# A hybrid decoder layer on eight cores: from one pass with streamed weights to two phases with resident weights

### What does this kernel compute?

```python
def reference(x, ...):                     # per batch element, float32
    u = rmsnorm(x, norm_mix_w)
    proj = u @ w_in                        # 1024 -> 2816
    hq, hf, hi, hg, att = split(proj)      # 4 x 512, and 768
    f = lb + (1 - lb) * sigmoid(hf)
    o_hg = hgrn2_chunkwise(hq * 128**-0.5, 1 - f, hi, log(f))   # state 4 x 128 x 128
    o_hg = rmsnorm(o_hg, hg_norm_w) * silu(hg)
    o_att = sliding_window_attention_with_sinks(att + b_attn)   # 8 heads, 2 kv heads, window 128
    h = x + concat(o_hg, o_att) @ w_out    # 1024 -> 1024
    v = rmsnorm(h, norm_ffn_w)
    gate = causal_depthwise_conv(v @ w_gate, conv_w, conv_b)    # 1024 -> 2816, 3 taps
    h = h + (silu(gate) * (v @ w_up)) @ w_down
    return rmsnorm(h, final_norm_w)
```

### What was edited?

The kernel makes two passes over all tokens. Phase 1 is the norm, in-projection, mixer and out-projection of all eight tiles, with w_in and w_out in SBUF from the start; x + mix is stored to a device tensor `h_mid`. Phase 2 is the second norm, the MLP and the final norm, with w_gate, w_up and w_down in SBUF. The phase 2 weights are cast straight into places of SBUF that phase 1 lets go of, some from the last tile's in-projection on, some behind its last steps (`WB_AFTER`); twelve of the first tile's 22 gate and up chunks stand among the last mixer's steps. In phase 1 the products between the mixer's steps are those of the next tile's in-projection and of the out-projection. In both phases the normed rows are turned by a transposing DMA on the sync queue. The residual is read again for the out-projection's addition, and h twice in phase 2. The attention mask moves from a VectorE product to `affine_select` on GpSimd; parts of the gate arithmetic also move to GpSimd, and the scan takes both operands at once without a mask.

```diff
-IN_PROJ = "g0 g1 g2 g3 f0 v0 f1 ak aq0 k0 v1 aq1 q0 f2 k1 v2 q1 f3 av ..."
-MIXER = "s0 x21 a30 t0 F2 p2 x30 d2 F1 a31 o0 s1 t1 F2 ..."       # F: down products
+# f g j q v ak av: in-projection of tile t+1; n c: norm of tile t+2; y: out-projection
+PERIOD = """
+s0 a00 f0
+u0 yp0
+a01 x00 yp1
+o0 b0 x01 zp v0
+p0 f1
+...
+x31 u3 n2 j1
+p3 c2 ak
+o3 d3 j2
+n3 y20
+r3 y21
+c3 z2 w5 j3
+av
+m3
+g0 g1 g2 g3
+"""
+PAIRS = ((0, 1), (2, 5), (6, 7))
+BANK_A, BANK_H1, BANK_H2, BANK_O = (3, 4), 5, 6, 7
 ...
+WB_AFTER = {   # when a phase 2 weight tile's place is free
+    ("g", 0): ("proj", "f", 7, 1), ("u", 0): ("proj", "q", 7, 1), ...
+    ("g", 7): ("pv1", 7, 3), ("u", 7): ("pv1", 7, 3),
+    ("g", 8): ("o", 7, 3), ("u", 8): ("o", 7, 3), ("g", 9): ("o", 7, 3), ("u", 9): ("o", 7, 3),
+    ("g", 10): ("rg", 7, 3), ("u", 10): ("rg", 7, 3),
+    ("d", 0): ("o", 7, 3), ("d", 1): ("sbf", 7, 3), ("d", 2): ("mixa", 7, 3), ...
+    ("d", 3): ("ho", 7, 3, 1), ("d", 4): ("ho", 7, 3, 1), ("d", 6): ("ho", 7, 3, 1), ...
+}
 def banks_of(piece, dense):
+    if kind in DENSE:                       # phase 1: every dense product, out too
+        return [(dense % 3, (end,) + key)]
 ...
 # TensorE: gone
-                if kind == "norm_b":
-                    for c in range(KC):
-                        ins = eng.transpose(out=pv[:, c, :], in_=ub[:, c * P:(c + 1) * P], identity=ident[:])
-                    ins.then_inc(sems["tr"], 1)
 # ScalarE: gone
-                elif kind == "norm_b":
-                    act(out=(vT if k else uT)[:, :, s * P:(s + 1) * P], in_=pv, func=AF.Copy).then_inc(sems["uT"], 1)
 # sync queue
-                elif kind == "w":            # reload of a slot from the scratch copy
-                        eng.dma_start(out=wsl[j % NW][:, 0:a * b], in_=scr_d[...])
-                elif kind == "wb":           # copy to the scratch
-                    eng.dma_start(out=scr_d[...], in_=wsl[j % NW][:, 0:a * b])
+                if kind == "xl":
+                    if n >= 4:
+                        line.wait_ge(*ev("ubf", *norm_key(n - 2 if n >= 6 else n - 4)))
+                    if k == 1:
+                        line.wait_ge(*dma("hst", t, s))
+                    signal(eng.dma_start(out=norm_in(*key)[:], in_=(h_d if k else x_d)[r0:r0 + P, :]), piece)
+                elif kind == "nt":
+                    if k == 0 and t >= 2:
+                        line.wait_ge(*ev("proj", "g", t - 2, 3))
+                    elif k == 1:
+                        line.wait_ge(*(ev("up", t - 1, NFC - 1) if t else ev("proj", "g", NST - 2, 3)))
+                    line.wait_ge(*ev("ubf", *key))
+                    signal(eng.dma_start_transpose(out=turned_in(k, t)[:, :, s * P:(s + 1) * P], in_=ubf[i % 2][:]), piece)
+                elif kind == "hst":
+                    signal(eng.dma_start(out=h_d[r0:r0 + P, :], in_=xr[(4 * t + s) % 3][:]), piece)
+                elif kind in ("xr", "hr"):   # residual x for phase 1, h for phase 2
+                    signal(eng.dma_start(out=xr[...][:], in_=(x_d or h_d)[r0:r0 + P, :]), piece)
 # GpSimd
+                elif kind == "wb":
+                    line.wait_ge(*ev(*WB_AFTER[key]))
+                    eng.dma_start(out=wbt[key][:], in_=w_src[m][:, o:o + n].rearrange(...)).then_inc(s_wb[key], 16)
+                elif kind == "ax":
+                        eng.affine_select(out=pt, in_=pt, pattern=[[0, 4], [1, P]], compare_op=ALU.is_ge, fill=0.0, ...)
```

More of the change, by code:

```diff
@@ L77 @@
-DOWN_TILES = [(4, 0), (4, 4), (4, 8), (4, 12), (4, 16), (2, 20)]
+IN_ORDER = (0, 8, 9, 1, 6, 7, 4, 5, 10, 2, 3)
+IN_TILE = {"f": 0, "g": 2, "j": 4, "q": 6}
+CHUNKS_EARLY = 12
+PERIOD = """
[4 more added lines that the diff above has]
+p0 f1
+r0 e0 v1
+d0 w2 b1 q0
+m0 a10 v2
+s1 f2
+u1 a11 x10 e1 y00
+o1 b2 x11 y01
+p1 z0 q1
+r1 d1 f3
+a20 w3 e2 n0 v3
+s2 m1 b3 q2
+u2 a21 x20 c0 y10
+o2 x21 e3 y11
+p2 z1 n1 q3
+fx d2 a30 c1 w4 r2
+a31 x30 s3 m2 j0
+x31 u3 n2 j1
[3 more added lines that the diff above has]
+r3 y21
@@ new lines @@
+c3 z2 w5 j3
[3 more added lines that the diff above has]
+"""
+LAST = """
+s0 a00 yp0
+u0 a01 x00 yp1
+zp G0
+o0 x01 U0
+p0 G1
+r0 V0 U1
+d0 V1 w2 m0 G2
+S0 S1 K0 a10 s1 U2
+u1 K1 G3
+a11 x10 V2 U3
+o1 x11 V3 G4
+p1 S2 S3 K2 U4
+r1 d1 K3 G5
+a20 V4 m1 U5
+s2 V5 G6
+S4 S5 K4 u2 a21 x20 U6
+o2 x21 K5 G7
+p2 V6 U7
+r2 d2 V7 G8
+S6 S7 K6 a30 m2 U8
+s3 K7 G9
+a31 x30 V8 U9
+o3 x31 V9 G10
+S8 S9 K8 p3 U10
+r3 d3 K9 V10 G11
+U11 V11
+m3 y00 y01 z0 S10 S11 K10 K11 w3
+y10 y11 z1
+y20 y21 z2
+y30 y31 z3
+"""
+FIRST = """
+f0 f1 b0 v0 n0 v1 b1 e0 f2 c0 v2 e1 f3 n1 b2 v3 q0 c1 e2 b3 q1 n2 q2 e3 c2 q3 fx n3 j0 c3 j1 j2 j3 ak av g0 g1 g2 g3
@@ L80 @@
+"""
 SIGNALS = {
-    "norm_a": ("sqr", "var", "rstd"),
-    "norm_c": ("ubf",),
-    "norm_b": ("tr", "uT"),
+    "na": ("sqr", "var", "rstd"),
+    "nc": ("ubf",),
     "final": ("fsq", "fvar", "frstd"),
     "final_c": ("fin",),
+    "f": ("proj", "fA", "fC"),
+    "b": ("zs", "fD", "md", "sub", "kx"),
+    "e": ("kt", "eb"),
+    "fx": ("fe", "lc", "fx"),
     "g": ("proj", "gsil"),
[L87 to L90, removed]
@@ L109 @@
+    "ak": ("proj", "akc", "ak"),
+    "av": ("proj", "vcar", "av"),
+    "h1": ("sc", "z1", "sp", "sbf"),
+    "h2": ("kv", "st"),
+    "h3": ("o", "sq"),
+    "h7": ("ss", "lnr", "rs"),
+    "h9": ("rg", "mixa"),
+    "a1": ("asc0", "asc1", "ex0", "ex1"),
     "ax": ("pm0", "pm1"),
@@ L111 @@
     "a4": ("dn0", "dn1", "dr", "oa0", "oa1"),
-    "acar": ("akc", "vcar"),
+    "out": ("ho", "hadd"),
+    "gate": ("gt", "gh", "gb", "gc", "ca"),
+    "up": ("up",),
+    "conv": ("cv1", "cv2"),
+    "silu": ("sl",),
+    "prod": ("act",),
     "down": ("dn",),
     "down_ev": ("dadd",),
[L115 to L121, removed]
-}
-WITH_TILE = ("g", "f", "aq", "q", "hi", "ak", "av", "down", "ffn_pe")
-PAIRS = ((2, 3), (4, 5), (6, 7))
+}
+DENSE = ("f", "g", "j", "q", "v", "ak", "av", "out")
+PAIRS = ((0, 1), (2, 5), (6, 7))
+BANK_A = (3, 4)
+BANK_H1 = 5
+BANK_H2 = 6
+BANK_O = 7
 class Line:
@@ L138, in wait_ge, with norm_key, norm_no @@
             self.got[sem.name] = n
-def root_on_pool(piece):
-    return piece[0] == "norm_a" and piece[1] == 0 and piece[2] > 0
+def norm_key(n):
+    return (0, n // 4, n % 4) if n < 32 else (1, (n - 32) // 4, n % 4)
+def norm_no(k, t, s):
+    return 32 * k + 4 * t + s
 def make_plan():
[L148 to L200, removed]
-        else:
[L202 to L209, removed]
-            for nh in range(2):
[L211 to L277, removed]
-    for s in range(NSUB + 1):
-        if s < NSUB:
-            add(("norm_a", 0, 0, s))
-            add(("norm_c", 0, 0, s))
-        if s > 0:
-            add(("norm_b", 0, 0, s - 1))
-        add(("ask", (0, 2, 2, 4, NW)[s]))
-    add(("nw", 1))
-    for st in range(NST):
-        in_proj(st, IN_PROJ)
-        if st == 0:
-            add(("nw", 2))
-        mixer(st, MIXER if st else MIXER_FIRST)
-        ffn(st)
-    for _ in down_gen(NST - 1):
-        pass
-    steps.extend(left)
-    plan = []
-    uses = {j: sum(1 for i in range(j) if wseq[i] == wid) for j, wid in enumerate(wseq)}
-    asked, free = 0, 0
-    finished = set()
-    copied = set()
-    for piece in steps:
-        upto = asked
-        if piece[0] == "ask":
-            upto = piece[1]
-        elif piece[0] == "done":
-            finished.add(piece[1])
-            while free in finished:
-                free += 1
-            upto = min(len(wseq), free + NW)
-        else:
-            plan.append(piece)
-            if piece[0] in WITH_TILE:
-                for j in (piece[-1], piece[-1] + 1) if piece[0] in ("hi", "ffn_pe") else (piece[-1],):
-                    if j not in copied and uses[j] == copy_at(*wseq[j]):
-                        copied.add(j)
-                        plan.append(("wb", j))
-        while asked < upto:
-            plan.append(("w", asked))
-            asked += 1
-    return plan, wseq, uses
@@ L324, in o_bank, with norm @@
-def o_bank(st, s):
-    return 6 - 2 * (s % 2)
-def a_bank(st, s, kvh):
-    return 6 - 2 * (s % 2) + kvh
+    plan = []
+    add = plan.append
+    def norm(kind, n):
+        key = norm_key(n)
+        if kind == "n":
+            add(("na",) + key)
+        else:
+            add(("nc",) + key)
+            add(("nt",) + key)
+            if n < 2:
+                add(("xl",) + norm_key(n + 4))
+            elif n in (2, 3):
+                add(("xr", 0, n - 2))
+            elif n + 2 < 64:
+                add(("xl",) + norm_key(n + 2))
@@ new lines, in out, with store, load_residual, tokens @@
+    def out(t, s, nh):
+        add(("out", t, s, nh))
+    def store(t, s):
+        add(("hst", t, s))
+    def load_residual(k):
+        if k < 32:
+            add(("xr", k // 4, k % 4))
+    def tokens(text, t):
+        for tok in text.split():
+            kind, n = tok[0], int(tok[1]) if tok[1:2].isdigit() else 0
+            nxt = t + 1
+            if tok in ("ak", "av", "fx"):
+                add((tok, nxt))
```

(221 more changed lines are left out.)

987 lines of the change are left out of this document (464 added, 523 removed), and 20 rows, old and new, of tables (FREED, WB_AFTER, place, wb_place).

### What did one profiled run look like?

How to read it: one execution, slowest core, us unless ns; L and a number is a source line. 1 busy time by engine, 2 the same in 40 slices (tenths; PEclk the granted TensorE clock), 3 DMA queues, 4 the chain that set the end, 5 groups by cost and what they waited for, 6 DMA issues and landing times.

```text
span 1618.4 us, 27107 instructions; the slowest of 8 cores (1592.4 to 1618.4 us)
## 1 busy us (share of the span) xinstructions
PE 1481.5 (92%) x8278; PEld 697.6 (43%) x8278; DVE 916.8 (57%) x1518; ACT 726.2 (45%) x1300; POOL 329.0 (20%) x690
## 2 busy tenths in 40 slices
PE   4657997979997999899999999999999999899998
PEld 2323443434444444454444444444444444444443
DVE  2443655726655375574657557564657656564652
ACT  5433454514463344653455445644456434544321
POOL 2101530104400043002420034001420035000320
PEclk9968998989999999999999999999999999999999
DMA  9995978999766896468746684557645685357656
GB/s 193 194 143 136 179 180 135 161 229 230 219 132 155 260 269 173 114 180 250 228 144 182 187 267 143 150 157 240 222 144 154 187 268 158 113 164 222 184 161 239
DMA packets 117467, 301.26 MB, mean 186 GB/s; under 512 B 43984, under 2 KB 44112, under 8 KB 117328
## 3 DMA queue, kind: packets, MB, share of 16 engines
q1 hardware_dynamic: 105520, 257.59, 54.4%
q0 software_dynamic: 11808, 41.95, 17.1%
HBM read 293.20 MB, written 39.85 MB: 206 GB/s over the span
## 4 chain that ended last, share of the span: by engine, by line
PE 76%; DMA 14%; DVE 5%; issue 3%; ACT 1%; SPq 1%; POOL 0%; DVEq 0%; ACTq 0%; POOLq 0%
PE ps L688 35%; PE ps L668 15%; PE ps L579 11%; PE ps L677 6%; DMA wscr<-wsl 4%; PE ps L594 4%; DMA wsl<-w_in 3%; DMA mixT<-oatt 2%; DMA wsl<-w_down 2%; DMA wsl<-wscr 2%; PE ps L569 2%; PE ps L644 1%; DVE R L863 1%; DMA xt<-x 1%; DVE oatt L920 1%
## 5 line engine op out<-in xcount | busy, mean ns | idle before, releaser
L688 PE MATMUL ps<-vT,wsl 128*128 128x512 bf16 x2816 | 618.0, 380 | 3.3 <-ACT vT L735 1.5
L688 PEld LDWEIGHTS ps<-vT,wsl 128*128 128x128 bf16 x2816 | 274.1, 98 | 333.3 <-issue 11.8
L668 PE MATMUL ps<-wsl,actT 128*128 128x512 bf16 x1408 | 331.9, 383 | 20.6 <-DMA wsl<-w_down 11.8
L579 PE MATMUL ps<-uT,wsl 128*128 128x512 bf16 x1088 | 249.3, 388 | 13.2 <-DMA wsl<-w_in 6.4
L962 DVE SCALAR_TENSOR_TENSOR R<-R,csts 128x512 f32<-128x512 f32 x176 | 132.3, 751 | 206.3 <-POOL R L1049 206.1
L820 ACT ACTIVATE R<-ps 128x512 f32<-128x512 f32 x176 | 105.2, 598 | 268.0 <-PE ps L688 267.7
L668 PEld LDWEIGHTS ps<-wsl,actT 128*128 128x128 bf16 x1408 | 133.6, 98 | 177.9 <-issue 36.8
L1046 POOL COPY carry<-R 128x2 f32<-128x2 f32 x176 | 58.6, 333 | 624.4 <-ACT R L820 620.4
L579 PEld LDWEIGHTS ps<-uT,wsl 128*128 128x128 bf16 x1088 | 106.1, 99 | 147.7 <-issue 30.8
L1049 POOL TENSOR_SCALAR R<-R,csts 128x512 f32<-128x512 f32 x176 | 155.6, 884 | 0.5 <-issue 0.3
L964 DVE SCALAR_TENSOR_TENSOR R<-R,csts 128x512 f32<-128x512 f32 x176 | 132.7, 754 | 18.7 <-DVE R L962 0.5
(11 more groups left out here) (116 smaller groups left out, 1354.0 us busy)
## 6 DMA issues: line engine op xcount, KB each, us to landing
wsl<-wscr SPq DMA_DIRECT2D x350, 512.0 KB, 5.1
wscr<-wsl SPq DMA_DIRECT2D x43, 512.0 KB, 11.1
xt<-x SPq DMA_DIRECT2D x32, 512.0 KB, 7.7
wsl<-w_up POOLq DMA_DIRECT2D x32, 512.0 KB, 9.0
out<-xt SPq DMA_DIRECT2D x32, 512.0 KB, 6.1
wsl<-w_down POOLq DMA_DIRECT2D x20, 512.0 KB, 11.3
wsl<-wscr SPq DMA_DIRECT2D x28, 256.0 KB, 3.9
wsl<-w_in POOLq DMA_DIRECT2D x11, 512.0 KB, 19.0
```

The lines of the kernel that those rows point to most:

```text
L579: ins = mm(ps[bank[piece][0]][:, 0:T], lhsT=wtile(w)[:, kc, m * P:(m + 1) * P], rhs=uT[:, kc, :], start=(kc == 0), stop=(kc == KC - 1))
L668: ins = mm(ps[si][:, 0:512], lhsT=actT[:, c, s * P:(s + 1) * P], rhs=wtile(w)[:, fc, :], start=(ti == DOWN_ORDER[0] and fc == 0), stop=(ti ...
L688: ins = mm(ps[bank[piece][half]][:, 0:T], lhsT=wtile(w + half)[:, kc, m * P:(m + 1) * P], rhs=vT[:, kc, :], start=(kc == 0), stop=(kc == K ...
```

### How fast was the old version?

| what | value |
|---|---|
| timed, three executions | 1,628.12 us median (1,614.63 to 1,640.19) |
| span of the profiled execution, its slowest core | 1,618.4 us |
| spans of the eight cores | 1,592.4 to 1,618.4 us |
| TensorE matmul busy | 1,481.5 us (92%) |
| VectorE / ScalarE / GpSimd busy | 916.8 (57%) / 726.2 (45%) / 329.0 us (20%) |
| device memory read / written | 293.20 / 39.85 MB |
| chain that ended last | PE 76%, DMA 14%, DVE 5%, issue 3% |

### What was expected?

TensorE was taken to bound the kernel: 1,481.5 busy us less 41 (transposes) and 35 (low clock) left 1,405; start 30, handover 10 plus 10, mixer 40, MLP waits 15 and tail 8 gave 1,518, about 1,525 timed; range 1,465 to 1,595.

### What happened to the run time?

Run time went up by 9.9%.

The changed kernel takes 1,787.9 us against 1,626.1 us: the ratio is 1.0994 (95% interval 1.0933 to 1.1054), slower by 10%. The forecast was 1,525 us.

What follows compares the result with a forecast made beforehand.

Steps and rivals of the forecast that it cites:

- That TensorE bounds the kernel and that its products stay: Whole kernel: TensorE is the limit; its dense products stay at 618.0, 331.9, 249.3 and 121.1 us.
- A mixer period loses about 5 us in dependencies: Mixer phase: each of eight periods loses about 5 us to dependencies, 40 us together.
- 1,405 us of TensorE work: Whole kernel: 1,481.5 busy us, less 41 for the transposes and 35 for the low clock.
- the forecast span (1,518 us): Whole kernel: the 1,405 us of work plus the listed losses and tail; about 1,525 us as timed.
- took the low clock off: Old kernel's gapped stretches, clock 0.62 to 0.87: an estimated 35 us of TensorE's busy time goes.
- The strongest way to the other side: Mixer phase two thirds busy, 20 us more per tile, handover stalling 40 us: 1,700 us; slower by over 2% at 0.06.
- the first projection done near 65 us: Start: eleven casts end near 55 us, the projection near 65 us for 35 us of work, 30 lost.
- The waits for the last transposing DMA at MLP tile borders: MLP phase: each tile waits about 2 us for its last transposing DMA, 15 us together.
- The handover to the MLP: Between phases: 18 weight tiles freed late, 57 us of casts against 49 of work: 10 lost, plus 10 low clock.
- Transposes and weight streaming: TensorE's transposes go (40.8 us work, 26.4 us waiting), as do slot reloads of five matrices, 350 of 512 KB.

### Why was the prediction wrong?

The prediction was 1,525 us and faster; the kernel took 1,787.9 us, 10% slower than the 1,626.1 us of before. The main cause is the order of work in in-order queues of the mixer phase, on GpSimd above all. With GpSimd's two gate sums moved later in GpSimd's own queue, and nothing else changed, the kernel took 1,691.2 us, so that order is worth 97 of the 162 us; with the state's decay and the product of the mixer's output and its gate also back on VectorE, out from behind GpSimd's norm roots (and about half as long there), it took 1,652.1 us. Together the two mends give back 136 of the 162 us.

Point by point:

- That TensorE bounds the kernel and that its products stay: right for the MLP phase. A tile there takes 118 us: 114 us of work (528 products at 1.727 us per eight), plus the waits. In the mixer phase no engine bounds; TensorE was busy 80 of 100 us, the others 35 to 49.
- "A mixer period loses about 5 us in dependencies": this step failed, and it is most of the error. The forecast's 1,405 us of TensorE work, less the 114 us for each MLP tile, leave 62 us for a mixer tile, with the loss 67; measured were 90.7. The loss was 29 us, not 5, and seven periods make 169 of the 268 us between the forecast span (1,518 us) and the profiled one (1,786.4 us). The forecast looked at the summed busy time of the engines, which was low, and at PSUM banks, not at what stands in front of what in GpSimd's queue, though the change put the masks, the gate sums, the decay and the gate product there, and 60 more of the norms' roots (88 instead of 28). Moving the roots instead of the products wasn't tried. The period fell to 78.1 us with the gate sums later in GpSimd's queue, and to 73.2 us with the decay and the gate product off it as well.
- The loss is partly clock. After a gap of 4 us eight products took 3.6 us instead of 1.89. The granted clock between 100 and 700 us was 0.88, and 0.94 with both mends; TensorE's busy time over the kernel fell from 1,503 to 1,453 us with them, for the same products. The forecast took the low clock off as if it belonged to the old kernel's weight traffic; gaps of another origin brought it back.
- The strongest way to the other side, as named, was a mixer phase at two thirds busy, 20 us more per tile, for three PSUM banks and one DMA queue, at 1,700 us. The size per tile was about right (24 us more than forecast) and the mechanism mostly wrong. With both mends of the queues and the same three banks TensorE's wait before the out-projection was 4.7 us instead of 37.3 us; and past the start no transposing DMA held TensorE in the mixer phase of the changed kernel, and with both mends three did, for 7.3 us in all.
- The start: the forecast had the first projection done near 65 us from the casts' own time. The first product alone started at 78.2 us and the tile's av product (the in-projection of the attention's v) at 118.3 us, 64 us later than before. The transposing DMAs and the fifteen casts of w_in and w_out share the DMA engines: two issues of transposes took 16.0 and 26.3 us instead of 1.3. With the casts held until the fourth transpose had landed the first product started at 32.7 us, but the gain was 27 us, since the second tile's transposes then met the same casts. With both mends of the queues it was 13 us.
- The waits for the last transposing DMA at MLP tile borders, forecast 15 us: measured 16.3. The handover to the MLP was forecast to lose 20 us, as weight casts would come late. For weights TensorE waited only 1.0 us, just behind it. It stood idle 33 of the 160 us between the last av product and the first down product, at a mean clock of 0.89. 26.2 us of that were six waits for VectorE's products, the longest, 11.2 us, behind a weight cast that held GpSimd's queue for 13.2 us. Neither mend changed that: with both, TensorE's gap was 10.5 us and the cast's wait 12.4 us. This part and the end together, 205 us, were still 5 us shorter than what follows the last av product before.
- Transposes and weight streaming left as forecast (w_out, though, had not passed through the slots before, so four matrices did and not five). But streaming cost the old kernel little where it mattered: its last four tiles took 187 us each, all included, against 90.7 + 118.3 = 209 us after and 191 us with both mends. The forecast comes to 183 us a tile (62 + 5 + 114 + 2). Of what the mended kernel still has in mixer gaps the largest are 32.9 us in the whole phase before the attention scores, for PSUM banks that VectorE's normalisation of the attention output holds. Whether another order closes those wasn't tried.

With both mends and the casts held back the kernel takes 1,639.5 us, within 2% of before (ratio 1.0110, 1.0034 to 1.0186). So what is shown is why it lost 10%; that the two-phase form could win was not.

### What carries over to other kernels?

When steps move to another engine, write down that engine's queue over one period with the time each input is ready, not only its busy share: an instruction that waits for a late input holds every ready one behind it, and an engine at 35% can stall the one that bounds. Put steps that others wait for ahead of steps whose input comes late; if an engine's idle time before an instruction is long while the next instruction's input is old, change the order before the engine. A DMA issue in a compute engine's queue counts as such an instruction, if it waits for something. Where small transfers on the critical path share the DMA engines with bulk loads, hold the bulk loads back or spread them, and count the later tiles' small transfers as well.

### What did the runs show of the hardware?

- The issue of a transposing DMA, 1.2 to 1.3 us with no casts queued, held the sync queue for 16.0 and 26.3 us with fifteen float32-to-bf16 casts of 512 KB queued, and for 9.6 and 17.0 us in the run where the casts began later. Everything behind it in that queue waited too.
- Gaps of 4.1 and 5.4 us before TensorE were followed by eight 128x512 products in 3.60 and 3.57 us instead of 1.89 us. Many such gaps held the mean granted clock of the mixer phase at 0.88, while all eight cores ran the nearly gapless MLP phase at 0.99 to 1.00.
- One mask of 128x512 bf16 took 0.65 us on GpSimd as a select and 0.42 us on VectorE as a product (0.58 us in the kernel where GpSimd kept its other mixer steps); where it stood in the queue moved it by 4 us.
